# Attention core of a streaming encoder: V columns stored twice, so that one matmul serves both query halves

## The chip, the cores and the metric

One Trainium2 chip, one program on all 8 cores. The time is device microseconds of the slowest core.

## The reference

One inference step of a two-layer encoder. Layer 0 mixes tokens by a convolution, layer 1 by sliding-window attention with 32 query heads in 4 groups (a key and value head serves 8 query heads), a relative-position bias and a sink per head. Both layers end in a gated feed-forward part. The part that this case is about, cut to what matters:

```
s = einsum('bnqhgd,bnkhd->bnhgqk', qb, kb) * ATTN_SCALE + bias
p = exp(s - mx)
p = p / (sum(p, axis=-1) + exp(sink - mx))
o = einsum('bnhgqk,bnkhd->bnqhgd', p, vb)
```

A block of 64 queries of the prompt reads its own 64 keys and the 128 before them. A sequence of the sample has 32 queries, which read 128 cached keys and their own 32. Head size is 64. The step returns the new K and V rows too, the tail of each cache among them.

## The kernel before

Each core owns 1024 frames of one prompt stream, 224 frames ahead of them and two sample sequences of 32 frames: 1312 columns, with the features on the partitions in 16 chunks of 128. Stages follow one another in program order, with a barrier of all engines between many of them: conv mixer, feed-forward 0, attention, feed-forward 1. The program is a list of operations for each engine in the order in which they are written down. `Sched` derives the waits from buffers: a reader waits for the last writer, a writer for the last writer and all readers. PSUM banks are marked `excl`, which makes a reader wait for earlier readers of the bank as well. Matmuls leave out waits on their own engine (`skip_self`); VectorE and ScalarE operations do not. A VectorE operation that touches the same bank or writes the same buffer as an earlier one therefore waits on VectorE's own semaphore. Each wait is an instruction of its own (L164).

The attention stage has these steps. `attn_setup` lays out all its buffers in the one big tile RW (the trace calls everything in it RW), loads the caches `CK` and `CVI`, writes the unchanged part of the new caches from them, converts them to bf16 on GpSimd, and builds the bias table `BT`. `attn_proj_tasks` computes K, then V, then Q. V for 19 overlapping blocks of 128 frames goes to `VT` by one ScalarE copy each (256 columns: 4 groups of 64). K lies on 128 partitions with the 64 rows of each group twice.

`attn_core` goes over 76 items: 17 query blocks of the prompt by 4 groups (68 items of 64 queries), then 2 sample sequences by 4 groups (8 items of 32 queries). The 8 heads of a group are two halves of 4 heads, so a half has 256 columns in a prompt item (`NC4`) and 128 in a sample item. Buffers alternate between two sets (`k`). An item has two stages:

- `stage_a`: four matmuls (L1199, L1202: keys by queries, for each half its first 128 keys and its last 64 or 32); four VectorE additions of the bias, in the order first keys of half 0, last keys of half 0, first keys of half 1, last keys of half 1; two ScalarE exponentials, which give `PT0` (128 keys) and `PT1` (64 or 32 keys) with both halves side by side.
- `stage_b`: four matmuls for P times V (L1227) and four with a matrix of ones for the denominator (L1237), each with 64 output rows: half 0 goes to partitions 0 to 63 of a bank, half 1 to partitions 64 to 127, both in columns 0 to `NC4`. Then three VectorE operations on 128 partitions: the sink is added to the denominator, the reciprocal is taken in place (L1244), and the numerator is multiplied by it into H.

The program writes `stage_a` of item i ahead of `stage_b` of item i-1. On VectorE the order in one turn is so: four bias additions of item i, denominator, reciprocal and product of item i-1. On TensorE it is four matmuls of item i and eight of item i-1. Helper lines are L346 (`mm`), L351 (`act`), L355 (`tt`) and L370 (`cp`); DMA loads of weights run on GpSimd's queue (L385).

Of the kernel before, what the change touches and what calls it, by code (L numbers as in the profile page):

```python
# [8 lines left out]
AF = mybir.ActivationFunctionType  # L9
ALU = mybir.AluOpType  # L10
# [229 lines left out]
class Prog:  # L240
# [35 lines left out]
    def alloc(self, ctx):  # L276
        nc = self.nc
        S = self.S
# [34 lines left out]
        self.d_out = S.dma_sem("d_out")  # L313
        self.d_rs = S.dma_sem("d_rs")
        self.d_xs = [S.dma_sem(f"d_xs{i}") for i in range(4)]
        self.sq_i = 0
# [660 lines left out]
    def attn_setup(self):  # L977
        RWt = self.RWt
        RWb = RWt[:, :].bitcast(BF16)
        o = 0  # L980

        def f32(n):
            nonlocal o
            v = RWt[:, o:o + n]
            o += n
            return v

        def b16(n):
            nonlocal o
            m = (n + 1) // 2  # L990
            v = RWb[:, 2 * o:2 * o + n]
            o += m
            return v
        self.KT = b16(4 * T).rearrange("p (k t) -> p k t", k=4)
        self.VT = b16(19 * 256).rearrange("p (j f) -> p j f", j=19)
        self.BT = f32(2 * 32 * 64).rearrange("p (b h q) -> p b h q", b=2, h=32)
        self.SE = f32(16 * 64).rearrange("p (h q) -> p h q", h=16)
        self.SB0 = [f32(512) for _ in range(2)]
        self.SB1 = [f32(512) for _ in range(2)]
        self.PT0 = [b16(512) for _ in range(2)]  # L1000
        self.PT1 = [b16(512) for _ in range(2)]
        self.DEN = [f32(256) for _ in range(2)]
        self.KS = b16(4 * 2 * 160).rearrange("p (k s t) -> p k s t", k=4, s=2)
        self.VSC = b16(2 * 256).rearrange("p (s f) -> p s f", s=2)
        self.VSN = b16(2 * 256).rearrange("p (s f) -> p s f", s=2)
        self.KSTATE = f32(4 * 128).rearrange("p (k t) -> p k t", k=4)
        self.VSTATE = f32(256)
        self.KSNEW = f32(4 * 2 * 32).rearrange("p (k s t) -> p k s t", k=4, s=2)
        self.VSNEWF = f32(2 * 256).rearrange("p (s f) -> p s f", s=2)
        self.CK = f32(4 * 2 * 128).rearrange("p (k s t) -> p k s t", k=4, s=2)  # L1010
        self.CVI = f32(2 * 256).rearrange("p (s f) -> p s f", s=2)
        self.EB = f32(255)
# [17 lines left out]
        S = self.S  # L1030
# [4 lines left out]
        S.finalize([self.bCK, self.bCVI, self.bEB, self.bRB], self.d_in)  # L1035
        S.dma("sp", lambda h: h.dma_start(out=self.o_kss[:, :, :, 0:96], in_=self.CK[0:64, :, :, 32:128]), self.d_out,
              reads=[self.bCK])
        for s in range(2):
            S.dma("sp", lambda h, s=s: h.dma_start(out=self.o_vss[s, 0:96, :], in_=self.CVI[32:128, s, :]), self.d_out,
                  reads=[self.bCVI])  # L1040
        self.ts("dve", self.KMB[:, 34:35], self.pvc("hm", 0), -1.0, 30000.0, ALU.add, ALU.mult, [self.bPV], [self.bKMB])
        self.ts("dve", self.KMB[:, 0:34], self.PV[:, PVO["ind"]:PVO["ind"] + 34], self.KMB[:, 34:35], None, ALU.mult, None,
# [3 lines left out]
        self.cp("pool", self.KS[:, :, :, 0:128], self.CK[:, :, :, :], [self.bCK], [self.bKS])  # L1046
        self.cp("pool", self.VSC[:, :, :], self.CVI[:, :, :], [self.bCVI], [self.bVSC])
        self.cp("dve", self.EBB[0:32, 0:255], self.EB[0:32, :], [self.bEB], [self.bEBB])
# [21 lines left out]
    def attn_proj_tasks(self):  # L1070
# [43 lines left out]
        def run_v(s):  # L1114
            wt = self.WT[s][:, :].rearrange("p (c f) -> p c f", c=NCH)
            for j in range(19):
                t0 = 32 + 64 * j
                bi = self.bank()
                self.mm(bi, self.PS[bi][:, 0:256], [(self.H[:, c, t0:t0 + 128], wt[:, c, :]) for c in range(NCH)],
                        [self.bW[s]] + hreads(t0, t0 + 128))  # L1120
                self.act(self.VT[:, j, :], self.PS[bi][:, 0:256], AF.Copy, [self.bPS[bi]], [self.bVT[j]])
                if j == 17:
                    self.cp("dve", self.VSTATE[:, :], self.PS[bi][:, 0:256], [self.bPS[bi]], [self.bVSTATE])
                    S.dma("sp", lambda h: h.dma_start(out=self.o_vst, in_=self.VSTATE[:, :]), self.d_out, reads=[self.bVSTATE])
            for sq in range(2):
                t0 = TP + 32 * sq
                bi = self.bank()
                self.mm(bi, self.PS[bi][0:32, 0:256], [(self.H[:, c, t0:t0 + 32], wt[:, c, :]) for c in range(NCH)],
                        [self.bW[s]] + hreads(t0, t0 + 32))
                self.act(self.VSN[0:32, sq, :], self.PS[bi][0:32, 0:256], AF.Copy, [self.bPS[bi]], [self.bVSN])  # L1130
# [25 lines left out]
    def attn_core(self):  # L1156
# [4 lines left out]
        def stage_a(it, job, kvh):  # L1161
            k = it % 2
            if job[0] == "p":
# [5 lines left out]
                M1 = 64  # L1169
                v0 = self.VT[:, n, kvh * 64:(kvh + 1) * 64]  # L1170
                v1 = self.VT[0:64, n + 2, kvh * 64:(kvh + 1) * 64]
                rv = [self.bVT[n], self.bVT[n + 2]]
# [4 lines left out]
            else:  # L1177
# [5 lines left out]
                M1 = 32  # L1183
                v0 = self.VSC[:, sq, kvh * 64:(kvh + 1) * 64]
                v1 = self.VSN[0:32, sq, kvh * 64:(kvh + 1) * 64]
                rv = [self.bVSC, self.bVSN]
                rk = [self.bKS]
                qsl = [self.Y[64 * hf:64 * hf + 64, 4 * kvh:4 * kvh + 4, q0:q0 + 32] for hf in range(2)]
                m0 = 0.0
                m1 = 0.0  # L1190
            rq = []
            for c in range(4 * kvh, 4 * kvh + 4):
# [25 lines left out]
        def stage_b(cx):  # L1218
            k, kvh, nq, M1, v0, v1, rv, ocols, NC4 = (cx[x] for x in ("k", "kvh", "nq", "M1", "v0", "v1", "rv", "ocols", "NC4"))
            bo = self.bank(); bs = self.bank()  # L1220
            for half in range(2):
                for blk in range(2):
                    lhs = v0 if blk == 0 else v1
                    rhs = (self.PT0[k][:, half * NC4:(half + 1) * NC4] if blk == 0
                           else self.PT1[k][0:M1, half * NC4:(half + 1) * NC4])
                    first = (half == 0 and blk == 0)
                    S.op("pe", lambda h, lhs=lhs, rhs=rhs, half=half, blk=blk, bo=bo, NC4=NC4: h.matmul(  # L1227
                        self.PS[bo][64 * half:64 * half + 64, 0:NC4], lhsT=lhs, rhs=rhs, start=(blk == 0), stop=(blk == 1)),
                        reads=(rv + [self.bPT0[k], self.bPT1[k]]) if first else (), writes=[self.bPS[bo]] if first else (),
                        inc=(half == 1 and blk == 1), skip_self=True)  # L1230
            for half in range(2):
                for blk in range(2):
                    lhs = self.ONES[:, 0:64] if blk == 0 else self.ONES[0:M1, 0:64]
                    rhs = (self.PT0[k][:, half * NC4:(half + 1) * NC4] if blk == 0
                           else self.PT1[k][0:M1, half * NC4:(half + 1) * NC4])
                    first = (half == 0 and blk == 0)
                    S.op("pe", lambda h, lhs=lhs, rhs=rhs, half=half, blk=blk, bs=bs, NC4=NC4: h.matmul(  # L1237
                        self.PS[bs][64 * half:64 * half + 64, 0:NC4], lhsT=lhs, rhs=rhs, start=(blk == 0), stop=(blk == 1)),
                        reads=[self.bPT0[k], self.bPT1[k], self.bONES] if first else (), writes=[self.bPS[bs]] if first else (),
                        inc=(half == 1 and blk == 1), skip_self=True)  # L1240
            den = self.DEN[k][:, 0:NC4].rearrange("p (h q) -> p h q", h=4)
            self.tt("dve", den, self.PS[bs][:, 0:NC4].rearrange("p (h q) -> p h q", h=4),
                    self.SE[:, kvh * 4:(kvh + 1) * 4, 0:nq], ALU.add, [self.bPS[bs], self.bSE], [self.bDEN[k]])
# [5 lines left out]
            self.tt("dve", self.H[:, 4 * kvh:4 * kvh + 4, ocols[0]:ocols[1]],  # L1249
                    self.PS[bo][:, 0:NC4].rearrange("p (h q) -> p h q", h=4), den, ALU.mult,  # L1250
                    [self.bPS[bo], self.bDEN[k]], wb)

# [166 lines left out]
```

How the kernel before makes its waits and increments, by code:

```python
            def run(e, h):  # L161
                for waits, fn, kind in e.ops:
                    for sem, val in waits:
                        h.wait_ge(sem, val)
                    if fn is None:
                        continue
                    ins = fn(h)
                    if kind[0] == "eng":
                        if kind[1]:
                            ins.then_inc(e.sem, 1)
                    else:
                        ins.then_inc(kind[1].sem, 16)
```

The softmax here doesn't subtract the row's maximum and nothing guards it: scores larger than these inputs give would overflow.

## Time and profile before

| | us |
|---|---|
| median of the 2 runs shown | 4857.82 (4646.84 and 5068.8) |
| the profiled execution, its own time | 4638.64 |
| its span on the slowest core (core 3) | 4636.9 |
| spans of the 8 cores | 4611.2 to 4636.9 |
| attention core, first matmul of it to the first of the next stage | 336.9 (2860.03 to 3196.97) |
| of it the 68 prompt items | 305.1 |

The span is counted from the first to the last instruction of the core. The profiled execution's own time is 1.7 us above its span. The lines of the profile are those of the kernel before.

### The profile page before, as it was taken

What the parts mean: (1) busy time and instruction counts of PE and PEld (TensorE: products, weight loads), DVE (VectorE), ACT (ScalarE), POOL (GpSimd) and SP (SyncE); (2) the same over time, 40 slices, a digit from 0 to 9 for tenths busy, and PEclk for the clock granted to TensorE, in tenths of its full rate; (3) what the DMA queues carried; (4) which work ended last, traced back from release to release, by engine and by line L of the source; (5) the groups of instructions that cost most, each with busy time, mean ns of one, the idle gap of its engine ahead of it and who ended that gap; (6) DMA issues with size and microseconds to landing.
All of it is one profiled execution on the core that took longest, in us unless ns stands there. A gap on an engine that the chain in (4) does not pass through costs nothing.

```text
span 4636.9 us, 61715 instructions; the slowest of 8 cores (4611.2 to 4636.9 us)
## 1 busy us (share of the span) xinstructions
PE 3782.4 (82%) x23744; PEld 1962.5 (42%) x23744; DVE 1528.9 (33%) x2602; ACT 1010.7 (22%) x1789; POOL 437.7 (9%) x587
## 2 busy tenths in 40 slices
PE   2169999677399989999996299999829999999990
PEld 0035555333155545554553164334405555555550
DVE  0133333323533323330003602884173343440004
ACT  2221111343511111111112512222361111111110
POOL 0101001000011111111110000000001111111100
PEclk9999999888599999999998598556959999999995
DMA  8956766334398988997655433002445555456754
GB/s 154 110 68 85 90 83 83 43 42 98 130 116 110 117 110 112 117 113 74 62 58 105 141 50 46 1 1 28 71 150 71 67 67 71 64 66 63 69 51 159
DMA packets 667697, 384.22 MB, mean 83 GB/s; under 512 B 187824, under 2 KB 653648, under 8 KB 666640
## 3 DMA queue, kind: packets, MB, share of 16 engines
q0 software_dynamic: 649776, 284.18, 51.6%
q1 hardware_dynamic: 17632, 96.09, 5.9%
q8 instruction: 193, 3.16, 0.3%
q14 instruction: 96, 0.79, 0.1%
HBM read 621.46 MB, written 42.95 MB: 143 GB/s over the span
## 4 chain that ended last, share of the span: by engine, by line
PE 73%; DVE 10%; DMA 7%; issue 5%; ACT 4%; SPq 1%; DVEq 0%; ACTq 0%; POOLq 0%; POOL 0%
PE ps L346 71%; DVE RW L355 4%; ACT H L351 3%; DMA WT<-w_mod 2%; DVE RW L1244 2%; DVE RW L366 2%; DMA Y<-rs 2%; DMA WT<-w_up 1%; DVE Y L355 1%; ACT SQ L351 1%; ACT RW L351 1%; DMA CFFN<-cffn 1%; PE ps L1227 1%; DVE ST L430 1%; PE ps L1237 1%
## 5 line engine op out<-in xcount | busy, mean ns | idle before, releaser
L346 PE MATMUL ps<-H,WT 128*128 128x512 bf16 (+4 forms) x11712 | 2055.4, 337 | 228.0 <-ACT H L351 174.6
L346 PEld LDWEIGHTS ps<-H,WT 128*128 128x128 bf16 x11712 | 1063.0, 98 | 1199.6 <-issue 259.8
L359 DVE TENSOR_SCALAR RW<-RW,PV 128x128 bf16<-128x128 bf16 (+1 forms) x600 | 166.4, 277 | 1049.7 <-ACT RW L351 770.7
L346 PE MATMUL ps<-Y,WT 128*128 128x512 bf16 (+3 forms) x2400 | 448.0, 340 | 77.8 <-ACT Y L351 67.9
L346 PE MATMUL ps<-RW,WT 128*128 128x512 bf16 (+2 forms) x2592 | 466.4, 335 | 0.0
L430 DVE RECIPROCAL ST<-ST 128x512 f32<-128x512 f32 (+3 forms) x24 | 65.7, 2771 | 1152.4 <-ACT ST L351 1152.4
L351 ACT ACTIVATE RW<-ps 128x512 f32<-128x512 f32 (+6 forms) x436 | 187.5, 430 | 976.1 <-PE ps L346 967.7
L346 PE MATMUL ps<-SQ,ONES 128*128 128x512 bf16 (+3 forms) x432 | 177.2, 419 | 234.6 <-ACT SQ L351 231.6
L346 PEld LDWEIGHTS ps<-Y,WT 128*128 128x128 bf16 x2400 | 223.4, 98 | 279.3 <-issue 83.8
L346 PEld LDWEIGHTS ps<-RW,WT 128*128 128x128 bf16 x2592 | 235.3, 97 | 210.9
L366 DVE SCALAR_TENSOR_TENSOR RW<-RW,PV 128x64 f32<-128x64 f32 (+2 forms) x352 | 300.2, 853 | 37.8 <-DVE RW L362 0.9
L346 PE MATMUL ps<-RW 128*128 128x512 bf16 (+2 forms) x1984 | 280.0, 302 | 0.0
L351 ACT ACTIVATE RW<-RW 128x1282 f32<-128x1282 f32 (+2 forms) x104 | 113.1, 1094 | 510.5 <-DVE RW L366 490.7
L351 ACT ACTIVATE H<-Y,MODT,DER 128x512 bf16<-128x512 f32 (+2 forms) x320 | 180.0, 599 | 162.3 <-DVE Y L355 149.9
L346 PEld LDWEIGHTS ps<-RW 128*128 128x128 bf16 x1984 | 161.0, 97 | 119.2
L346 PEld LDWEIGHTS ps<-SQ,ONES 128*128 128x128 bf16 x432 | 43.2, 100 | 349.3 <-issue 334.0
L355 DVE TENSOR_TENSOR RW<-ps,RW 128x256 f32<-128x256 f32 (+3 forms) x380 | 140.3, 398 | 148.7 <-PE ps L1202 124.3
L351 ACT ACTIVATE H<-ps 128x512 bf16<-128x512 f32 (+2 forms) x96 | 48.8, 509 | 640.7 <-PE ps L346 640.7
L370 POOL COPY RW<-RW 128x4 f32<-128x4 f32 (+2 forms) x180 | 69.5, 386 | 1122.1 <-DVE RW L359 1064.4
L346 PE MATMUL ps<-SCB,WT 128*128 128x3 bf16 x3072 | 88.9, 165 | 99.3 <-DMA WT<-w_mod 99.3
L385 POOL DMA_DIRECT2D WT<-w_mod x96 | 109.9, 1147 | 427.9 <-PE ps L346 424.3
L355 DVE TENSOR_TENSOR Y<-RW,ST 128x512 f32<-128x512 f32 (+1 forms) x192 | 117.3, 613 | 81.4 <-ACT H L351 80.6
(70 smaller groups left out, 2146.2 us busy)
## 6 DMA issues: line engine op xcount, KB each, us to landing
WT<-w_mod POOLq DMA_DIRECT2D x96, 1024.0 KB, 12.0
WT<-w_up POOLq DMA_DIRECT2D x88, 1024.0 KB, 9.3
WT<-w_down POOLq DMA_DIRECT2D x64, 704.0 KB, 8.7
rs<-RW SPq DMA_DIRECT2D x3, 10496.0 KB, 28.7
Y<-rs SPq DMA_DIRECT2D x32, 576.0 KB, 4.3
WT<-w_in POOLq DMA_DIRECT2D x16, 1024.0 KB, 11.0
RW<-xin SPq DMA_DIRECT2D x16, 656.0 KB, 23.7
Y<-xin SPq DMA_DIRECT2D x16, 656.0 KB, 4.0
```

Of the source, the lines that this page charges most:

```text
L346: lambda h, l=l, r=r, st=(first and i == 0), sp=(last and i == n - 1): h.matmul(out_ap, lhsT=l, rhs=r, start=st, stop=sp),
L351: self.S.op("act", lambda h: h.activation(out=out, in_=in_, func=func, scale=scale, bias=bias), reads=reads, writes=writes)
L355: self.S.op(eng, lambda h: h.tensor_tensor(out=out, in0=in0, in1=in1, op=op), reads=reads, writes=writes)
L359: self.S.op(eng, lambda h: h.tensor_scalar(out=out, in0=in0, scalar1=s1, scalar2=None, op0=op0), reads=reads, writes=writes)
L366: self.S.op("dve", lambda h: h.scalar_tensor_tensor(out=out, in0=in0, scalar=scalar, in1=in1, op0=op0, op1=op1), reads=reads, writes=writes)
L370: self.S.op(eng, lambda h: h.tensor_copy(out=out, in_=in_), reads=reads, writes=writes)
L385: self.S.dma("pool", lambda h, dst=dst, srcv=srcv: h.dma_start(out=dst, in_=srcv), self.dW[s], writes=[self.bW[s]])
L430: self.S.op("dve", lambda h, a=a, b=b: h.reciprocal(out=st[:, a:b], in_=st[:, a:b]), reads=bw, writes=bw)
L1227: S.op("pe", lambda h, lhs=lhs, rhs=rhs, half=half, blk=blk, bo=bo, NC4=NC4: h.matmul(self.PS[bo][64 * half:64 * half + 64, 0:NC4], lhsT=l ...
L1237: S.op("pe", lambda h, lhs=lhs, rhs=rhs, half=half, blk=blk, bs=bs, NC4=NC4: h.matmul(self.PS[bs][64 * half:64 * half + 64, 0:NC4], lhsT=l ...
L1244: S.op("dve", lambda h, k=k, NC4=NC4: h.reciprocal(out=self.DEN[k][:, 0:NC4], in_=self.DEN[k][:, 0:NC4]), reads=[self.bDEN[k]], writes=[se ...
```

## The change

V is stored twice side by side: `VT`, `VSC` and `VSN` hold 128 columns for each group, the 64 of V and the same 64 again. A matmul with these 128 columns as weights gives the product on partitions 0 to 63 and once more on 64 to 127. `stage_b` then runs over both halves (512 columns) at once: two matmuls for P times V and two for the denominator, with 128 output rows each. Of the result, half 0 is read from partitions 0 to 63, columns 0 to 255, and half 1 from partitions 64 to 127, columns 256 to 511. The denominator addition and the final product become two VectorE operations each, one for each half. The reciprocal stays one operation.

The second matmul of each pair now contracts over all 128 rows, so rows 64 to 127 of `PT1` and the unused rows of `VSN` are set to zero at setup, and rows 32 to 63 of each `PT1` again ahead of its first sample item. The copies into `VT`, `VSC` and `VSN` are made twice. For space, `CK` and `CVI` now lie on top of `SB0` and `SB1`, and the copies out of them have a semaphore of their own, for which the first writers of `SB0` and `SB1` wait.

```
-        self.VT = b16(19 * 256).rearrange("p (j f) -> p j f", j=19)
+        self.VT = b16(19 * 512).rearrange("p (j f) -> p j f", j=19)
...
+        self.CK = self.RWt[:, self._sb0_off:self._sb0_off + 1024].rearrange("p (k s t) -> p k s t", k=4, s=2)
+        self.CVI = self.RWt[:, self._sb1_off:self._sb1_off + 512].rearrange("p (s f) -> p s f", s=2)
...
-        self.cp("pool", self.VSC[:, :, :], self.CVI[:, :, :], [self.bCVI], [self.bVSC])
+        for u in range(2):
+            self.cp("pool", self.VSC[:, :, :].rearrange("p s (k u d) -> p s k u d", k=4, u=2)[:, :, :, u, :],
+                    self.CVI[:, :, :].rearrange("p s (k d) -> p s k d", k=4), [self.bCVI], [self.bVSC])
+        for b_ in self.bSB0 + self.bSB1:
+            b_.readers.extend(self.bCK.readers + self.bCVI.readers)
+        S.op("dve", lambda h: h.memset(self.VSN[:, :, :], 0.0), writes=[self.bVSN])
+        for i in range(2):
+            S.op("dve", lambda h, i=i: h.memset(self.PT1[i][64:128, :], 0.0), writes=[self.bPT1[i]])
...
-                self.act(self.VT[:, j, :], self.PS[bi][:, 0:256], AF.Copy, [self.bPS[bi]], [self.bVT[j]])
+                for u in range(2):
+                    self.act(self.VT[:, j, :].rearrange("p (k u d) -> p k u d", k=4, u=2)[:, :, u, :],
+                             self.PS[bi][:, 0:256].rearrange("p (k d) -> p k d", k=4), AF.Copy, [self.bPS[bi]], [self.bVT[j]])
...
+            if job[0] == "s" and it < 17 * 4 + 2:
+                S.op("dve", lambda h, k=k: h.memset(self.PT1[k][32:64, :], 0.0), writes=[self.bPT1[k]])
...
+            NCOL = 2 * NC4
             bo = self.bank(); bs = self.bank()
+            self.mm(bo, self.PS[bo][:, 0:NCOL], [(v0, self.PT0[k][:, 0:NCOL]), (v1, self.PT1[k][:, 0:NCOL])],
+                    rv + [self.bPT0[k], self.bPT1[k]])
+            self.mm(bs, self.PS[bs][:, 0:NCOL], [(self.ONES[:, :], self.PT0[k][:, 0:NCOL]), (self.ONES[:, :], self.PT1[k][:, 0:NCOL])],
+                    [self.bPT0[k], self.bPT1[k], self.bONES])
             for half in range(2):
-                for blk in range(2):
...
+                ps_ = slice(64 * half, 64 * half + 64)
+                self.tt("dve", self.DEN[k][ps_, 0:NC4].rearrange("p (h q) -> p h q", h=4),
+                        self.PS[bs][ps_, half * NC4:(half + 1) * NC4].rearrange("p (h q) -> p h q", h=4),
+                        self.SE[ps_, kvh * 4:(kvh + 1) * 4, 0:nq], ALU.add, [self.bPS[bs], self.bSE], [self.bDEN[k]])
...
+            for half in range(2):
+                ps_ = slice(64 * half, 64 * half + 64)
+                self.tt("dve", self.H[ps_, 4 * kvh:4 * kvh + 4, ocols[0]:ocols[1]],
+                        self.PS[bo][ps_, half * NC4:(half + 1) * NC4].rearrange("p (h q) -> p h q", h=4),
+                        self.DEN[k][ps_, 0:NC4].rearrange("p (h q) -> p h q", h=4), ALU.mult,
+                        [self.bPS[bo], self.bDEN[k]], wb)
```

## Rows read from the trace of the kernel before

**Rows 1.** The page, 40 slices of the span: granted clock of TensorE.

```profile
PEclk9999999888599999999998598556959999999995
```

**Rows 2.** Busy time by stretch (prompt items, sample items): engines, clock, DMA share, GB/s.

```profile
2860.03:3165.17 305.14, 280.10 (x810) 98.02 (x809) 267.05 (x469) 89.73 (x135) 0.00 (x0) 0.51 0.00 1
3165.17:3196.97 31.80, 25.69 (x106) 12.23 (x105) 25.08 (x63) 7.26 (x18) 0.00 (x0) 0.50 0.00 1
```

**Rows 3.** The chain in order of time, two places of the attention core.

```profile
2898.35 1.76 DVE RW L1244
...
2913.00 1.44 PE ps L1227 x4
```

**Rows 4.** VectorE's timeline, one prompt item, from narrow windows: start, us, instructions merged.

```profile
2895.72 0.42 DVE L355 TENSOR_TENSOR H<-ps,RW 128x256 bf16<-128x256 f32 x1
2896.06 0.41 DVE L355 TENSOR_TENSOR RW<-ps,RW 128x256 f32<-128x256 f32 x1
2896.65 0.42 DVE L355 TENSOR_TENSOR RW<-ps,RW 64x256 f32<-64x256 f32 x1 [0.17 <-DVE RW L355]
2896.99 0.93 DVE L355 TENSOR_TENSOR RW<-ps,RW 128x256 f32<-128x256 f32 x2
2897.50 0.75 DVE L355 TENSOR_TENSOR RW<-ps,RW 64x256 f32<-64x256 f32 x2
2897.84 0.41 DVE L355 TENSOR_TENSOR RW<-ps,RW 128x256 f32<-128x256 f32 x1
2898.35 1.75 DVE L1244 RECIPROCAL RW<-RW 128x256 f32<-128x256 f32 x1
2900.21 0.42 DVE L355 TENSOR_TENSOR H<-ps,RW 128x256 bf16<-128x256 f32 x1
```

**Rows 5.** TensorE and ScalarE around the same item.

```profile
2897.60 1.33 ACT L351 ACTIVATE RW<-RW,KMB 128x512 bf16<-128x512 f32 x2 [3.15 <-PE ps L1237]
2899.18 1.44 PE L1227 MATMUL ps<-RW 128*64 128x256 bf16 x4 [0.30 <-ACT RW L351]
2900.55 1.47 PE L1237 MATMUL ps<-RW,ONES 128*64 128x256 bf16 x4
```

**Rows 6.** Groups of 2860 to 3196 us by form: busy, mean ns, idle before.

```profile
L355 DVE TENSOR_TENSOR RW<-ps,RW 64x256 f32<-64x256 f32 x136 | 56.7, 417 | 18.7 <-DVE RW L355 11.4
```

**Rows 7.** Weight loads of 512-column matmuls at the lower clock, start of K projection.

```profile
2661.55 0.15 PEld L346 LDWEIGHTS ps<-H,WT 128*128 128x128 bf16 x1 [0.28 <-issue]
2661.98 0.15 PEld L346 LDWEIGHTS ps<-H,WT 128*128 128x128 bf16 x1 [0.28 <-issue]
```

**Rows 8.** Idle time ahead of the reciprocals of 60 prompt items: us, times.

```profile
  DVE RW L355: 3.7, 8
```

**Rows 9.** VectorE's timeline, one sample item, bias additions of half 1.

```profile
3179.10 0.65 DVE L355 TENSOR_TENSOR RW<-ps,RW 128x128 f32<-128x128 f32 x2
3179.47 0.48 DVE L355 TENSOR_TENSOR RW<-ps,RW 32x128 f32<-32x128 f32 x2
```

**Rows 10.** Timeline, both ends of the attention core.

```profile
2866.06 0.42 DVE L355 TENSOR_TENSOR RW<-ps,RW 128x256 f32<-128x256 f32 x1 [1.92 <-PE ps L1237]
...
3194.66 0.29 DVE L355 TENSOR_TENSOR RW<-ps,RW 128x128 f32<-128x128 f32 x1 [1.14 <-PE ps L1237]
...
3196.97 9.58 PE L346 MATMUL ps<-H,WT 128*128 128x512 bf16 x32 [2.42 <-DVE H L355]
...
3208.29 3.61 PE L346 MATMUL ps<-H,WT 128*128 128x512 bf16 x16
```

**Rows 11.** Setup (timeline), and groups: V projection on ScalarE, memsets and a copy on VectorE.

```profile
2648.48 1.21 DVE L370 CAST RW<-RW 32x255 bf16<-32x255 f32 x2 [3.72 <-DMA RW<-relb]
...
L351 ACT ACTIVATE RW<-ps 128x256 bf16<-128x256 f32 x20 | 7.7, 384 | 27.0 <-PE ps L346 27.0
...
L810 DVE MEMSET RW<- 128x160 f32 x16 | 2.8, 192 | 0.0
...
L370 DVE COPY RW<-RW 128x1024 f32<-128x1024 f32 x1 | 0.7, 694 | 1.0 <-ACT RW L351 1.0
```

More of the change, by code:

```diff
@@ L314, in alloc @@
         self.d_rs = S.dma_sem("d_rs")
+        self.d_pass = S.dma_sem("d_pass")
         self.d_xs = [S.dma_sem(f"d_xs{i}") for i in range(4)]
@@ L994, in attn_setup @@
         self.KT = b16(4 * T).rearrange("p (k t) -> p k t", k=4)
-        self.VT = b16(19 * 256).rearrange("p (j f) -> p j f", j=19)
+        self.VT = b16(19 * 512).rearrange("p (j f) -> p j f", j=19)
         self.BT = f32(2 * 32 * 64).rearrange("p (b h q) -> p b h q", b=2, h=32)
         self.SE = f32(16 * 64).rearrange("p (h q) -> p h q", h=16)
+        self._sb0_off = o
         self.SB0 = [f32(512) for _ in range(2)]
+        self._sb1_off = o
         self.SB1 = [f32(512) for _ in range(2)]
@@ L1003, in attn_setup @@
         self.KS = b16(4 * 2 * 160).rearrange("p (k s t) -> p k s t", k=4, s=2)
-        self.VSC = b16(2 * 256).rearrange("p (s f) -> p s f", s=2)
-        self.VSN = b16(2 * 256).rearrange("p (s f) -> p s f", s=2)
+        self.VSC = b16(2 * 512).rearrange("p (s f) -> p s f", s=2)
+        self.VSN = b16(2 * 512).rearrange("p (s f) -> p s f", s=2)
         self.KSTATE = f32(4 * 128).rearrange("p (k t) -> p k t", k=4)
@@ L1009, in attn_setup @@
         self.VSNEWF = f32(2 * 256).rearrange("p (s f) -> p s f", s=2)
-        self.CK = f32(4 * 2 * 128).rearrange("p (k s t) -> p k s t", k=4, s=2)
-        self.CVI = f32(2 * 256).rearrange("p (s f) -> p s f", s=2)
+        self.CK = self.RWt[:, self._sb0_off:self._sb0_off + 1024].rearrange("p (k s t) -> p k s t", k=4, s=2)
+        self.CVI = self.RWt[:, self._sb1_off:self._sb1_off + 512].rearrange("p (s f) -> p s f", s=2)
         self.EB = f32(255)
@@ L1035, in attn_setup @@
         S.finalize([self.bCK, self.bCVI, self.bEB, self.bRB], self.d_in)
-        S.dma("sp", lambda h: h.dma_start(out=self.o_kss[:, :, :, 0:96], in_=self.CK[0:64, :, :, 32:128]), self.d_out,
+        S.dma("sp", lambda h: h.dma_start(out=self.o_kss[:, :, :, 0:96], in_=self.CK[0:64, :, :, 32:128]), self.d_pass,
               reads=[self.bCK])
         for s in range(2):
-            S.dma("sp", lambda h, s=s: h.dma_start(out=self.o_vss[s, 0:96, :], in_=self.CVI[32:128, s, :]), self.d_out,
+            S.dma("sp", lambda h, s=s: h.dma_start(out=self.o_vss[s, 0:96, :], in_=self.CVI[32:128, s, :]), self.d_pass,
                   reads=[self.bCVI])
+        ptag = ("dma", self.d_pass, self.d_pass.count)
+        self.bCK.readers = [t for t in self.bCK.readers if t[1] is not self.d_pass] + [ptag]
+        self.bCVI.readers = [t for t in self.bCVI.readers if t[1] is not self.d_pass] + [ptag]
         self.ts("dve", self.KMB[:, 34:35], self.pvc("hm", 0), -1.0, 30000.0, ALU.add, ALU.mult, [self.bPV], [self.bKMB])
@@ L1129, in run_v @@
                         [self.bW[s]] + hreads(t0, t0 + 32))
-                self.act(self.VSN[0:32, sq, :], self.PS[bi][0:32, 0:256], AF.Copy, [self.bPS[bi]], [self.bVSN])
+                for u in range(2):
+                    self.act(self.VSN[0:32, sq, :].rearrange("p (k u d) -> p k u d", k=4, u=2)[:, :, u, :],
+                             self.PS[bi][0:32, 0:256].rearrange("p (k d) -> p k d", k=4), AF.Copy, [self.bPS[bi]], [self.bVSN])
                 self.cp("dve", self.VSNEWF[0:32, sq, :], self.PS[bi][0:32, 0:256], [self.bPS[bi]], [self.bVSNEWF])
@@ L1169, in stage_a @@
                 M1 = 64
-                v0 = self.VT[:, n, kvh * 64:(kvh + 1) * 64]
-                v1 = self.VT[0:64, n + 2, kvh * 64:(kvh + 1) * 64]
+                v0 = self.VT[:, n, kvh * 128:(kvh + 1) * 128]
+                v1 = self.VT[:, n + 2, kvh * 128:(kvh + 1) * 128]
                 rv = [self.bVT[n], self.bVT[n + 2]]
@@ L1183, in stage_a @@
                 M1 = 32
-                v0 = self.VSC[:, sq, kvh * 64:(kvh + 1) * 64]
-                v1 = self.VSN[0:32, sq, kvh * 64:(kvh + 1) * 64]
+                v0 = self.VSC[:, sq, kvh * 128:(kvh + 1) * 128]
+                v1 = self.VSN[:, sq, kvh * 128:(kvh + 1) * 128]
                 rv = [self.bVSC, self.bVSN]
@@ L1221, in stage_b @@
             for half in range(2):
-                for blk in range(2):
[L1223 to L1240, printed above, removed]
@@ L1241, in stage_b @@
-            den = self.DEN[k][:, 0:NC4].rearrange("p (h q) -> p h q", h=4)
-            self.tt("dve", den, self.PS[bs][:, 0:NC4].rearrange("p (h q) -> p h q", h=4),
-                    self.SE[:, kvh * 4:(kvh + 1) * 4, 0:nq], ALU.add, [self.bPS[bs], self.bSE], [self.bDEN[k]])
+                ps_ = slice(64 * half, 64 * half + 64)
+                self.tt("dve", self.DEN[k][ps_, 0:NC4].rearrange("p (h q) -> p h q", h=4),
+                        self.PS[bs][ps_, half * NC4:(half + 1) * NC4].rearrange("p (h q) -> p h q", h=4),
+                        self.SE[ps_, kvh * 4:(kvh + 1) * 4, 0:nq], ALU.add, [self.bPS[bs], self.bSE], [self.bDEN[k]])
@@ L1248, in stage_b @@
                 wb += self.bufs(self.bH, c, ocols[0], ocols[1])
-            self.tt("dve", self.H[:, 4 * kvh:4 * kvh + 4, ocols[0]:ocols[1]],
-                    self.PS[bo][:, 0:NC4].rearrange("p (h q) -> p h q", h=4), den, ALU.mult,
-                    [self.bPS[bo], self.bDEN[k]], wb)
+            for half in range(2):
[4 more added lines that the diff above has]
+                        [self.bPS[bo], self.bDEN[k]], wb)
         prev = None
```

## The prediction

> **What bounds the kernel now.** I read the page first. In its clock line most of the 40 slices read 8 or 9 and a few single ones 5; three in a row, 26 to 28, read 5, 5, 6 [rows 1]. At 116 us each they are the attention core. The change works inside that dip only, so everything else of the span stays, unless something moved into it costs time (below).
>
> The second view is busy time by stretch. The 68 prompt items take 305.1 us and the 8 sample items 31.8 us. In the prompt items TensorE is busy for 280.1 us, VectorE for 267.1 and ScalarE for 89.7, at clock 0.51, which is the 1.2 GHz level [rows 2]. Two engines at 92% and 88% leave open which of them sets the pace. The chain of waits says that both do, in turns: in some items it runs through VectorE's reciprocal, in others through the matmuls of `stage_b` [rows 3].
>
> So I looked at one item operation by operation on VectorE. Starts there are 2895.72 (product of the item before), 2896.06 (first bias addition), 2896.65, 2896.99, 2897.50, 2897.84 (denominator), 2898.35 (reciprocal) and 2900.21 (next product) [rows 4]. The steps between them are 0.34, 0.59, 0.34, 0.51, 0.34, 0.51 and 1.86 us, together 4.49 us. Nothing in this ring waits for another engine. The reader is to see two kinds of step. An operation that doesn't depend on the one ahead starts 0.34 us after it, though each lasts 0.41 or 0.42 us, so they overlap. An operation that touches the same bank or buffer as the one ahead waits for VectorE's own semaphore, and starts 0.51 or 0.59 us after it. 68 items of 4.49 us are 305.3 us, and the stretch took 305.1 (its first item starts with its buffers free, and a few others are longer). VectorE's ring sets the pace, and its 12% of idle time is made of waits for itself, which other engines' work can't fill.
>
> The other path is nearly as long. The exponentials of an item start at 2897.60, its matmuls L1227 at 2899.18 and L1237 at 2900.55 for 1.47 us, so the bank for the denominator is ready at 2902.02 [rows 5]. The denominator in VectorE's next turn is due at 2897.84 + 4.49 = 2902.33, only 0.3 us later. Now and then it comes late: ahead of 8 of 60 reciprocals VectorE shows 0.46 us of idle time where the usual step has 0.10 [rows 8]. I read that as about 0.36 us lost 8 times, 2.9 us in all.
>
> **The change part by part.**
>
> *Matmuls of `stage_b`.* Eight matmuls with 256 columns (1.44 + 1.41 us from first start to last end) become four with 512 columns. Weights for such a matmul at this clock are loaded every 0.43 us [rows 7], so the four take 1.7 us, 1.1 us less. The denominator's bank is then ready 1.1 us earlier. As VectorE doesn't wait for it, this gives back only the late cases: 2.9 us, and I estimate 0.7 us more in the sample items, where the same stall is seen. At the ends there is no cover: VectorE waits 1.92 us for the first item's matmuls and 1.14 us for the last item's [rows 10]. With shorter matmuls I take 0.8 us off the first and 0.6 us off the last. Gain together: 5.0 us.
>
> *VectorE in the prompt items.* Two operations on 128 partitions by 256 become four on 64 by 256. Half the partitions make no operation shorter: additions on 64 partitions took 417 ns on average [rows 6], those on 128 took 0.41 us [rows 4]. Both new operations depend on the one ahead: the second denominator addition reads the same bank and writes the same `DEN`, and the second product reads the same bank and writes the same chunks of H. Each is so a step with a wait. Such a step took 0.51 us twice in the ring, and 0.59 us once [rows 4]. The step of 0.59 follows the first addition of an item, whose successor must wait for ScalarE's reads of `SB1` as well. The new ones wait for VectorE alone, so I take 0.51. The low bound is a step without a wait, 0.34, the high one 0.59. For 68 items: 68 x 2 x 0.51 = 69.4 us (low 46.2, high 80.2).
>
> What happens behind the second product can't be read off, because no VectorE operation of this stage starts at partition 64. The next bias addition follows it without a wait on VectorE. I keep the 0.34 us step of today; the bound above is a step with a wait, 0.17 us more for each of 76 items, 12.9 us, and below there is nothing to gain, as the next addition can't overlap more than its like does.
>
> *VectorE in the sample items.* The step between dependent additions of 128 columns is 3179.47 - 3179.10 = 0.37 us [rows 9]. Two more in each of 8 items: 5.9 us (low 3.2, with 0.17 us less for each as in the prompt items; high 7.2, with 0.08 more). I take it as wholly exposed, since TensorE's work there shrinks too. Zeroing `PT1` ahead of two sample items adds two operations: a memset of 160 columns took 192 ns [rows 11], with a step's wait 0.35 us each, 0.7 us.
>
> *Setup.* The three memsets stand ahead of a cast that waits 3.72 us for the DMA of `relb` [rows 11]. With 0.69 us for the 1024-column copy [rows 11] as the bound of the largest, and 0.2 to 0.7 for the other two, they fit under that wait. Uncovered they would cost 1 to 2 us. The second copy into `VSC` on GpSimd is ahead of the load of `w_v`, which is used some 48 us later. The passes of the cache to the output are issued at the same place; only their semaphore differs, and the first addition of the core, 200 us later, waits for them, long after they landed.
>
> *V projection.* ScalarE makes two copies for each block. One took 384 ns, and it was idle for 27.0 us between 20 of them, 1.35 us each [rows 11]. A second copy with its wait (0.38 + 0.2 us) fits. TensorE has eight banks to go round and doesn't wait. Cost nothing; if ScalarE fell behind, at most 20 x 0.2 us.
>
> *Does TensorE become the bound?* Its part of a turn would be 1.3 us of `stage_a`, 0.3 us of wait for ScalarE, and 1.7 us: 3.3 us against VectorE's 5.5. No.
>
> *The sum.* 69.4 + 5.9 + 0.7 - 5.0 = +71.0 us. The profiled execution took 4638.64 us, so 4709.6; I forecast 4710 us, 1.5% more. Of the two runs shown one took 4646.84, 8 us more; the median of 4857.82 is the middle between it and the other of 5068.8, and so 219 us above the execution that I sum against. Less than 2% (93 us here, so up to 4731) is about what a measurement of this kernel can't tell from no change.
>
> Two pages speak to the dependent step. The Trainium skill, VectorE: DVE Perf Modes, section The DRAIN you can't avoid, says that a semaphore after each operation costs nothing extra, since the pipe empties between operations anyway. This trace differs: 0.34 us without the wait and 0.51 with it [rows 4]. By that rule each new operation would cost its bare duration of 0.42, and the first term would be 57 us.
>
> **The rivals.**
>
> (a) *The jump to partition 64 holds the next operation.* If the first bias addition may not overlap the product of the upper half, the 0.34 us step becomes 0.42 to 0.51: 76 x 0.08 to 0.17 = 6 to 13 us more, 4716 to 4723. Against it speaks nothing in the trace; for it, nothing either. The Trainium skill, the same page, section Two Vector instructions with no wait between them, states such a rule: an operation that starts in another group of 32 partitions than the last one did is held until all earlier ones have finished. No run here shows it so far.
>
> (b) *Only busy time counts.* If the waits of VectorE on itself can shrink when the ring gets longer, each new operation costs 0.34 us: 46.2 + 3.2 + 0.7 - 5.0 = +45, 4684. For it: 12% idle [rows 2]. Against it: the 0.51 us steps recur at the same place.
>
> (c) *Slower by more than 2%: every change of start partition costs a full hand-over.* There are four in an item: into and out of the upper half, for the denominator and for the product. If each costs 0.17 us over the forecast, the 76 items grow by 76 x 0.68 = 52 us, and the time is about 4762, 2.7% more. It passes 2% from 21 / (76 x 4) = 0.07 us for each of the four. For it: no such operation exists in the trace of before. Against it: three of the four have a wait in front already, in which such a cost could hide.
>
> (d) *TensorE's relief is a gain.* The chain of waits names the eight matmuls in some items [rows 3], and a reader may expect 1.1 us back in each. For 68 items that is 75 us, which would about cancel the VectorE term: near 4640. Against it: TensorE finishes 0.3 us before VectorE asks. To be faster by 2% VectorE's additions would have to vanish too. The clock belongs here: with less to do TensorE may be granted 1.2 GHz a little longer or shorter behind the core. Today the first 32 matmuls of the next stage take 9.58 us, where 16 take 3.61 later [rows 10], 2.4 us lost; I put 3 us on either side.
>
> **How the numbers follow.** The forecast has 0.55, (a) 0.2, (b) 0.1, (c) 0.1, (d) with its result within 2% 0.03, faster by more than 2% 0.02. The range reaches down to (b), 4684, and up to all high bounds at once: 80.2 + 12.9 + 7.2 + 0.7 - 5.0 = +96, with 3 us for the clock 4738. It leaves out (c), (d) and the rest, 0.15. Of the range a part lies over 4731, and with (c) that gives slower 0.13; faster 0.02; within 2% 0.85.
>
> **What would show it.** In the profile after, VectorE's turn in a prompt item should be about 5.5 us, with two more 64x256 operations for each item and steps of 0.51 us behind their partners; 0.34 us from the last product to the next addition (0.42 or more for (a)). TensorE should be busy for less of the stretch (four matmuls of 0.43 us), with its waits for ScalarE grown, and the stalls ahead of the reciprocal should be gone. The chain should run through VectorE alone. The stretch of the core should be near 408 us, and setup, V projection and the stages behind should be as before. The prediction is wrong if the new operations' steps differ from 0.51 us, if the matmuls take longer than 0.43 us each so that VectorE waits again, or if the time changes outside the core.

## The result, and the profile after

The changed kernel is slower: ratio 1.0198, 95% interval 1.018 to 1.0217, over undisturbed executions of both (the quickest took 4727.6 us, the quickest of before 4634.3). The interval has 2% inside it, so whether the change costs more or less than that can't be told. On any chip some executions show a lower clock and take some per cent longer, in both kernels (the profile of e8 below is of such a one), which is why the medians of all runs (4976.6 and 4818.2) say less than this ratio. The profiled execution of after has a span of 4728.2 us, 91 us more than that of before. The forecast was +71. It stands at 4710 us because it was added to the profiled execution of 4638.64 us; the median of all runs of after lies far above it and above its range.

First the attention core by stretch, prompt items and sample items, with the columns as in [rows 2].

```profile
2868.40:3254.10 385.70, 215.93 (x544) 60.73 (x552) 333.82 (x610) 91.05 (x137) 0.00 (x0) 0.50 0.00 1
3254.10:3289.32 35.22, 13.27 (x56) 5.97 (x58) 28.05 (x77) 5.91 (x16) 0.21 (x1) 0.50 0.00 0
```

The prompt items take 385.7 us against 305.1, the sample items 35.2 against 31.8, together 84.0 more. TensorE's busy time fell from 280.1 to 215.9 us, VectorE's rose from 267.1 to 333.8. The four wide matmuls of an item take 1.86 us (below) where 1.7 was forecast. TensorE's relief was worth little, as VectorE sets the pace.

Now one turn of VectorE, from narrow windows, to be laid beside [rows 4].

```profile
2930.69 0.94 DVE L356 TENSOR_TENSOR RW<-ps,RW 64x256 f32<-64x256 f32 x2
2931.20 0.43 DVE L356 TENSOR_TENSOR RW<-ps,RW 64x256 f32<-64x256 f32 x1
2931.73 1.75 DVE L1250 RECIPROCAL RW<-RW 128x256 f32<-128x256 f32 x1
2933.59 0.42 DVE L356 TENSOR_TENSOR H<-ps,RW 64x256 bf16<-64x256 f32 x1
2934.11 0.43 DVE L356 TENSOR_TENSOR H<-ps,RW 64x256 bf16<-64x256 f32 x1
2934.57 0.42 DVE L356 TENSOR_TENSOR RW<-ps,RW 128x256 f32<-128x256 f32 x1
```

From start to start: denominator of half 0 to half 1 0.51 us, to the reciprocal 0.53, to the product of half 0 1.86, to half 1 0.52, and to the next bias addition 0.46. The last of these was 0.34 before [rows 4]. The turn, from one reciprocal to the next, is 5.67 us against 4.49, and 68 x 5.67 = 385.6 us is the stretch of 385.7.

The chain of waits of after doesn't run through VectorE alone as I expected. A piece of it:

```profile
2935.51 0.42 DVE RW L356
...
2936.75 0.71 ACT RW L352
...
2937.70 1.86 PE ps L347 x4
2939.56 0.32 PE ps L1218
2939.89 0.36 PE ps L1221
2940.25 0.42 DVE RW L356
```

It reads as if the bias addition at 2940.25 had waited for the matmul that ends in that moment. By the program it can't have: TensorE works one item ahead, and that matmul belongs to the item after. The two times agree by chance. In e1 and e3 below they no longer agree.

A rougher measure of the core that can be had for all cores is the time from the first to the last load of `w_o`, which are issued on either side of it:

```profile
L386 POOL DMA_DIRECT2D WT<-w_o x8: 1140/1141/1149, 2838.0 to 3378.9; - x8
```

On this core it is 540.9 us. As the mean of the 8 cores it is 458.2 us before and 541.0 after, +82.8. The other stages, measured the same way between loads, differ by about 2 us at most, but for the first feed-forward stage (first load of `w_up` to first of `w_down`): 1023.3 before and 1031.1 after. Its code is unchanged. Below, "core" means this mean between the loads of `w_o`.

### The profile page after: what moved, and what is told of

It is laid out like the page before. It is cut to its first block, busy times and chain, and to the rows that moved or that the text cites. A ratio compares the mean times of both kernels' runs of the same rounds, so it can differ in the third digit from the quotient of the medians.

```text
span 4728.2 us, 61099 instructions; the slowest of 8 cores (4701.7 to 4728.2 us)
## 1 busy us (share of the span) xinstructions
PE 3674.7 (78%) x23076; PEld 1919.0 (41%) x23440; DVE 1601.6 (34%) x2759; ACT 1018.5 (22%) x1810; POOL 438.5 (9%) x588
## 4 chain that ended last, share of the span: by engine, by line
PE 70%; DVE 9%; DMA 9%; issue 6%; ACT 5%; SPq 1%; DVEq 0%; ACTq 0%; POOL 0%; POOLq 0%
PE ps L347 69%; DVE RW L356 4%; DMA WT<-w_up 3%; ACT H L352 3%; DMA WT<-w_mod 2%; DVE RW L367 2%; ACT RW L352 2%; DMA Y<-rs 2%; DVE Y L356 1%; ACT SQ L352 1%; DMA CFFN<-cffn 1%; DVE ST L431 1%; DVE RW L1250 1%; SPq L700 0%; PE ps L1221 0%
## 5 line engine op out<-in xcount | busy, mean ns | idle before, releaser
L347 PE MATMUL ps<-H,WT 128*128 128x512 bf16 (+3 forms) x11490 | 2031.7, 336 | 261.9 <-issue 128.1
L347 PE MATMUL ps<-RW 128*128 128x512 bf16 (+2 forms) x2099 | 349.6, 321 | 188.2 <-ACT RW L352 170.2
L352 ACT ACTIVATE RW<-ps 128x512 f32<-128x512 f32 (+4 forms) x457 | 195.2, 427 | 981.5 <-PE ps L347 970.9
L347 PE MATMUL ps<-SQ,ONES 128*128 128x512 bf16 (+2 forms) x374 | 155.2, 426 | 229.4 <-ACT SQ L352 227.9
L347 PEld LDWEIGHTS ps<-RW 128*128 128x128 bf16 x2136 | 171.3, 97 | 323.1 <-issue 203.8
L356 DVE TENSOR_TENSOR RW<-ps,RW 128x256 f32<-128x256 f32 (+3 forms) x456 | 172.0, 402 | 157.3 <-PE ps L1221 124.0
L352 ACT ACTIVATE RW<-RW,KMB 128x512 bf16<-128x512 f32 (+1 forms) x136 | 90.8, 714 | 290.4 <-DVE RW L356 290.4
```

Of the source, the lines that this page charges most:

```text
L347: lambda h, l=l, r=r, st=(first and i == 0), sp=(last and i == n - 1): h.matmul(out_ap, lhsT=l, rhs=r, start=st, stop=sp),
L352: self.S.op("act", lambda h: h.activation(out=out, in_=in_, func=func, scale=scale, bias=bias), reads=reads, writes=writes)
L356: self.S.op(eng, lambda h: h.tensor_tensor(out=out, in0=in0, in1=in1, op=op), reads=reads, writes=writes)
```

## The experiments

**E1: the split alone.** On the kernel before, only VectorE's two operations are split.

```
-            self.tt("dve", den, self.PS[bs][:, 0:NC4]...
+            for half in range(2):
+                ps_ = slice(64 * half, 64 * half + 64)
+                self.tt("dve", self.DEN[k][ps_, 0:NC4]..., self.PS[bs][ps_, 0:NC4]..., self.SE[ps_, ...]...
...
(the product likewise)
```

> The kernel before, with its eight narrow matmuls and single V columns, and only the denominator addition and the final product split into an operation for partitions 0 to 63 and one for 64 to 127. Theory A (VectorE's ring sets the pace, the split is the whole cost): the turn of a prompt item becomes 5.66 us as in the changed kernel (4.49 + 0.51 + 0.52 + 0.14 for the two steps behind the upper halves), the core grows by about 85 us from 336.9, and the time is 1.8 to 2.0% above before. Rival B (part of the cost comes from the wide matmuls, the longer setup or the V copies): clearly less, 1.3% or less.

Its profile has the core at 543.8 us, 85.6 more than before. There is no interval for its ratio. Its two quickest executions took 4756.8 and 4762.9 us, and the eight quickest of the kernel before on the same chip 4664.5 on average, so it is about 2.0% slower. TensorE's timeline:

```profile
2942.57 1.44 PE L1227 MATMUL ps<-RW 128*64 128x256 bf16 x4 [1.56 <-ACT RW L351]
2943.94 1.47 PE L1237 MATMUL ps<-RW,ONES 128*64 128x256 bf16 x4
2945.34 0.39 PE L1199 MATMUL ps<-Y,RW 64*128 64x256 bf16 x1
2945.66 0.42 PE L1202 MATMUL ps<-Y,RW 64*64 64x256 bf16 x1
```

and VectorE's in the same turn:

```profile
2942.27 1.75 DVE L1246 RECIPROCAL RW<-RW 128x256 f32<-128x256 f32 x1
2944.13 0.95 DVE L355 TENSOR_TENSOR H<-ps,RW 64x256 bf16<-64x256 f32 x2
2945.11 0.42 DVE L355 TENSOR_TENSOR RW<-ps,RW 128x256 f32<-128x256 f32 x1
2945.70 2.13 DVE L355 TENSOR_TENSOR RW<-ps,RW 64x256 f32<-64x256 f32 x5 [0.17 <-DVE RW L355]
2947.94 1.75 DVE L1246 RECIPROCAL RW<-RW 128x256 f32<-128x256 f32 x1
```

The turn is 2947.94 - 2942.27 = 5.67 us, the same as after, though TensorE works 1 us longer per item. The bias addition starts at 2945.11, a whole microsecond ahead of the matmul's end at 2946.08 that the chain of after put before it. So the split of VectorE's operations by itself costs the core all of the 82.8 us, and 2.8 more.

**E2: the wide matmuls alone.** All of the change, with VectorE's operations whole again (they leave out half 1, whose result lies in the columns behind `NC4`).

```
-            for half in range(2):
-                ps_ = slice(64 * half, 64 * half + 64)
...
+            den = self.DEN[k][:, 0:NC4].rearrange("p (h q) -> p h q", h=4)
+            self.tt("dve", den, self.PS[bs][:, 0:NC4]...
```

> The changed kernel with the denominator addition and the product as single operations on 128 partitions and columns 0 to NC4, as before; the results of half 1 are left wrong, all else (double V columns, wide matmuls, zeroing, aliases, second copies) stays. Theory A: the turn is 4.49 us again with no late items, so the core takes 330 to 333 us against 336.9, and the time is 0.1% below before, 4632. Rival B (setup, V copies, wide matmuls or the moved buffers cost the 8 us that the core doesn't explain): 0.1 to 0.3% above before, with the extra time outside the core.

Ratio 0.9995 (0.9949 to 1.0041); the core is 453.4 us, 4.8 less than before. VectorE's reciprocals start at 2939.92, 2944.41 and 2948.90, turns of 4.49 us. In the core the wide matmuls cost nothing. Of the 4.8 us only a part is TensorE's relief: e5 below has the narrow matmuls of before, and its core is already 2.5 us shorter.

**E3: both halves on the lower partitions.** The changed kernel with one edit in each of the two loops.

```
-                ps_ = slice(64 * half, 64 * half + 64)
+                ps_ = slice(0, 64)
```

> The changed kernel with both operations of each pair on partitions 0 to 63 (the upper half of the result is left out; DEN's upper rows are set to one once). Same number of operations, same sizes, same waits, but no operation starts at partition 64. Theory A1 (a start at another partition holds the operation behind it): the step from the last product to the next bias addition goes from 0.46 back to 0.34 us, the one from the denominator to the reciprocal from 0.53 to 0.51, the turn from 5.66 to 5.53, the core is 9 to 11 us shorter than in the changed kernel, 1.75% above before. Rival A2 (the 0.46 us come from the two waits or from the half size, not from the partition): turn 5.66 as in the changed kernel, 2.0%.

Ratio 1.0155 (1.0091 to 1.022); core 530.2 us, 10.8 less than after. From narrow windows:

```profile
2945.16 0.42 DVE L356 TENSOR_TENSOR H<-ps,RW 64x256 bf16<-64x256 f32 x1
2945.68 0.42 DVE L356 TENSOR_TENSOR H<-ps,RW 64x256 bf16<-64x256 f32 x1
2946.03 0.41 DVE L356 TENSOR_TENSOR RW<-ps,RW 128x256 f32<-128x256 f32 x1
```

Inside the pair the step is 0.52 us as after, but the next addition follows after 0.35 instead of 0.46. The turn is 5.52. With nothing changed in the loop but the start partition, 0.15 us per item are gone: the hold is real, and it is the partition that causes it. This is what the Trainium skill, VectorE: DVE Perf Modes, section Two Vector instructions with no wait between them, says; the trace agrees, with 0.46 against 0.35 us.

**E4: no wait inside the pairs.** The second operation of each pair is issued without waits (they share no element), and everything behind it waits for the pair as before.

```
+                if half == 0:
+                    self.tt("dve", o_, i_, s_, ALU.add, [self.bPS[bs], self.bSE], [self.bDEN[k]])
+                else:
+                    self.ride(lambda h, ...: h.tensor_tensor(out=o_, in0=i_, in1=s_, op=ALU.add), ...)
```

> The changed kernel, with the second operation of each pair issued without a wait on VectorE (the two touch different partitions and columns, so nothing orders them). Theory A1 (own semaphore costs 0.17 us, but a start at partition 64 holds the operation until the one ahead is done): the steps inside the pairs go from 0.51 and 0.52 to 0.43 to 0.46, the turn from 5.66 to 5.5, 1.7 to 1.8% above before. Rival A2 (no hold): both steps become 0.34, the turn 5.32, 1.5%. Rival A3 (a semaphore costs nothing, the pipe empties anyway): nothing changes, 2.0%.

Ratio 1.019 (1.012 to 1.026), too wide to tell; the core does: 530.5 us, 10.5 less than after, with turns of 5.52 us.

```profile
2943.88 0.42 DVE L356 TENSOR_TENSOR H<-ps,RW 64x256 bf16<-64x256 f32 x1
2944.32 0.43 DVE L1278 TENSOR_TENSOR H<-ps,RW 64x256 bf16<-64x256 f32 x1
2944.78 0.42 DVE L356 TENSOR_TENSOR RW<-ps,RW 128x256 f32<-128x256 f32 x1
```

The step inside the pair is 0.44 us: less than with the wait (0.52), more than the 0.34 of two operations on the same partitions [rows 4]. So a wait on the own engine costs 0.08 us over the hold, and 0.17 where there is no hold. That a wait costs nothing (A3) is refuted, and with it, for this kernel, the rule of the Trainium skill, VectorE: DVE Perf Modes, section The DRAIN you can't avoid, that a semaphore costs nothing extra: here it is 0.08 to 0.17 us a wait.

**E5: setup and copies alone.** The changed kernel with the old `stage_b` on the first 64 of each 128 columns (`v0 = self.VT[:, n, kvh * 128:kvh * 128 + 64]`).

> The changed kernel with stage_b of the kernel before: V is stored twice, the zeroing, the moved buffers, the second copies and the additional semaphore are all there, but the matmuls are the eight narrow ones (first 64 of each 128 columns) and VectorE's operations are whole. Theory A: ratio 1.000, stages outside the core as before, core 458 us between the loads of w_o or 1 us more for the two memsets ahead of the sample items. Rival B: 1.002, with the time in the first feed-forward stage.

Ratio 1.0025 (0.9992 to 1.0059), which can't be told from no change, and first feed-forward stage 1030.8. The core is 455.7 us where 458 was expected: 2.5 us less than before, with the matmuls and the VectorE operations of before.

Single turns show where they are. In the kernel before, 8 of the 67 turns between reciprocals of prompt items are long, 4.84 to 4.86 us instead of 4.49. The first of them is the turn behind the reciprocal at 2898.35 [rows 4]:

```profile
2902.33 0.41 DVE L355 TENSOR_TENSOR RW<-ps,RW 128x256 f32<-128x256 f32 x1
2903.19 1.75 DVE L1244 RECIPROCAL RW<-RW 128x256 f32<-128x256 f32 x1 [0.46 <-DVE RW L355]
```

The denominator addition starts at 2902.33, exactly when it is due, so its bank wasn't late. The extra 0.35 us stand between it and the reciprocal. Such a turn comes every eighth time. In e5 no turn between prompt items is as long as 4.84 us, and from the first to the last reciprocal of the prompt items it takes 301.1 us where before takes 303.4. E2 takes 300.9, so in the prompt items the wide matmuls give only 0.1 to 0.2 us. What causes the long turns, and why they go when only buffers and copies change, is open.

**E7 and e10: both kernels again, on two other chips.**

> The kernel before once more, unchanged, for its stages on this chip. Theory A (the first feed-forward stage, whose code is the same in all kernels, differs by chip and execution): from the first load of w_up to the first of w_down about 1040 us, as in the other kernels on this chip, against 1023.3 in the first profile of before. Rival B (the longer stage comes from the changes): 1023 again.

> The changed kernel once more, unchanged, for its ratio and its stages on one chip with the kernel before. Theory A (the whole difference is the core, 82.8 us between the profiles' stages): ratio 1.0178, or 1.0175 to 1.0185, and the first feed-forward stage as long as in the kernels beside it. Rival B (some 8 us more from outside the core belong to the change): ratio 1.0198.

The core measured 458.1 us in the kernel before (e7) and 541.1 in the changed one (e10), +83.0, as in the first profiles. E7 and e10 ran on different chips, so they aren't the pair on one chip that was meant. The first feed-forward stage took 1047.8 us in the one and 1044.4 in the other. Over all profiles but that of e8 it lay between 1023 and 1048, and the order has nothing to do with the kernel. Part of what varies there are TensorE's waits for loads of `w_up`, 36.4 to 47.7 us on the cores looked at. There is no interval for e10. Its two quickest executions took 4745.8 and 4754.9 us, and the eight quickest of before beside it 4660.2 on average, so it is about 1.9% slower. That lies between 1.78% (A) and 1.98% (B) and decides nothing.

**E8 and e11: the other way to relieve TensorE.** On the kernel before, the loops over `blk` and `half` in `stage_b` change places, so neighbouring matmuls write to different partitions.

```
-            for half in range(2):
-                for blk in range(2):
+            for blk in range(2):
+                for half in range(2):
```

> The kernel before, with the four matmuls for P times V and the four for the denominator each in the order first keys half 0, first keys half 1, last keys half 0, last keys half 1, so that neighbours write to different partitions. VectorE is untouched. If neighbours then overlap, the eight matmuls take 1.4 to 2 us instead of 2.85. Theory A (VectorE's ring sets the pace): only the late items and the two ends come back, 3 to 5 us, ratio 0.999, the turn stays 4.49. Rival B (TensorE sets the pace in the items where the chain names it): 20 us or more, ratio 0.995.

> The kernel before with the interleaved order of the eight matmuls once more, for a profile with all cores at the same clock. Matmuls overlap (four in 0.78 us, as with the merged additions), VectorE's turn stays 4.49 us. Theory A: 3 to 5 us gained in the core (453 to 455 against 458), ratio 0.999. Rival B: 20 us.

E11 is the kernel of e8 once more, and the numbers are those of its profile:

```profile
2935.90 0.78 PE L1227 MATMUL ps<-RW 128*64 128x256 bf16 x4 [1.94 <-ACT RW L351]
2936.61 0.78 PE L1237 MATMUL ps<-RW,ONES 128*64 128x256 bf16 x4
...
2939.28 1.75 DVE L1244 RECIPROCAL RW<-RW 128x256 f32<-128x256 f32 x1
```

Eight matmuls take 1.5 us instead of 2.85 [rows 5], less than the four wide ones. The core is 455.2 us, 3.0 less. The reciprocal before that one starts at 2934.79, 4.49 us earlier: VectorE's ring again.

The expectation was that the late items come back, and they don't. The idle time ahead of e11's first 60 reciprocals reads as it does in [rows 8]:

```profile
L1244 DVE RECIPROCAL RW<-RW x60: 1752/1753/1754, 2880.6 to 3147.9; 128x256 f32<-128x256 f32 x60
  DVE RW L355: 3.7, 8
```

With the eight matmuls 1.3 us shorter the same 8 turns of 4.84 us are there, so TensorE isn't their cause. From the first to the last reciprocal of the prompt items e11 takes 303.0 us (before 303.4); the rest of the 3.0 us lies at the two ends and in the sample items.

**E6: fewer operations on VectorE.** On the kernel before, the two bias additions of a half become one of 512 columns in prompt items.

```
-                kt1 = [self.KT[64 * hf:64 * hf + 64, kvh, q0:q0 + 64] for hf in range(2)]
+                kt1 = [self.KT[64 * hf:64 * hf + 64, kvh, q0:q0 + 128] for hf in range(2)]
...
+                self.tt("dve", self.SBW[k][:, :, half * NC4:(half + 1) * NC4]...,
+                        self.PS[bx[half]][:, 0:2 * NC4].rearrange("p (b h q) -> p b h q", b=2, h=4), self.BT[:, :, hs:hs + 4, 0:nq], ALU.add,
```

> The kernel before; in the prompt items the four bias additions of 256 columns become two of 512 columns (first and last keys of a half together; the last keys are padded to 128 rows, whose upper half isn't used). Theory A: the ring loses two operations and the waits on VectorE: from 4.49 to about 3.95 us (0.6 + 0.6 instead of 1.78); TensorE and ScalarE then set the pace at 4.2 to 4.5, as their path was 0.3 us short of VectorE's. Gain 0 to 20 us, ratio 0.996 to 1.0. Rival B (VectorE still alone): 37 us, 0.992.

Ratio 0.9967 (0.9931 to 1.0002), core 455.1 us. VectorE has time now and waits for TensorE:

```profile
2943.25 0.42 DVE L355 TENSOR_TENSOR RW<-ps,RW 128x256 f32<-128x256 f32 x1 [0.27 <-PE ps L1246]
2943.78 1.75 DVE L1253 RECIPROCAL RW<-RW 128x256 f32<-128x256 f32 x1
...
2947.72 0.42 DVE L355 TENSOR_TENSOR RW<-ps,RW 128x256 f32<-128x256 f32 x1 [0.27 <-PE ps L1246]
2948.25 1.75 DVE L1253 RECIPROCAL RW<-RW 128x256 f32<-128x256 f32 x1
```

The turn is 4.47 us here. Elsewhere turns of 4.83 us with a wait and of 4.11 us without one alternate, with the same mean. TensorE's path does set it, as theory A said of what comes next; e9, which shortens that path, shows it.

**E9: both.** The edits of e6 and e8 together.

> Both edits of the two kernels before together. Theory A: the turn follows VectorE's ring to 3.95 us, the core is 68 x 0.54 + 3 = 40 us shorter than before, ratio 0.991, faster than both kernels of the case. Rival B (matmuls in that order don't overlap): no more than with the merged additions alone.

Ratio 0.9915 (0.9886 to 0.9943), core 428.8 us, 29.4 less than before and 112 less than after.

```profile
2932.23 1.75 DVE L1253 RECIPROCAL RW<-RW 128x256 f32<-128x256 f32 x1
...
2936.34 1.75 DVE L1253 RECIPROCAL RW<-RW 128x256 f32<-128x256 f32 x1
```

The turn is 4.11 us, 0.38 less than before where 0.54 was expected. The additions of 512 columns are longer than I took them to be: in the turn shown the two with the denominator take 1.81 us, and the denominator alone 0.41, so 1.40 us for the two where 1.2 was expected. This kernel is faster than both, by 0.85% than the kernel before.

## Why the prediction fell short

The forecast was 4709.6 us from 4638.64, +71.0, with 0.85 for a change within 2%. The measured ratio of 1.0198 is +91.8 us on that base; against the changed kernel's own profile (4729.8 us) it is +91.2. This is inside the range, whose upper end was 4738, but the forecast ratio of 1.0153 lies outside the measured interval, and the sum is some 20 us short: 11.8 us in the core and about 9 outside it. The 0.85 for less than 2% can't be judged, as the interval has 2% inside it.

*What bounds the kernel* was read rightly: VectorE's ring of 4.49 us, which e1, e2 and e11 show by taking the parts one at a time.

*The split, 69.4 us.* The steps inside the pairs were taken as 0.51 and measured 0.51 and 0.52. This was right.

*The step that failed* is the sentence on what happens behind the second product, "I keep the 0.34 us step of today". It measured 0.46. The addition behind a start at partition 64 is held until the product, which lasts 0.43 us, has ended. Together with 0.02 more ahead of the reciprocal and 0.01 inside the second pair that is 0.15 us in each of 68 items, 10.2 us, and e3, which changes nothing in the loop but the partition, gives back 10.8 of the core. It was rival (a), at 6 to 13 us, with a chance of 0.2. I had no row for it and chose the row of operations that all start at partition 0; that choice was the mistake, as the operation behind the jump was exactly what that row didn't have.

*The sample items, 5.9 + 0.7 us.* The sample stretch grew by 3.4 us as a whole [rows 2], but it is cut by TensorE's matmuls and has the end of the core in it, so the two terms aren't measured by themselves.

*The relief of TensorE, 5.0 us.* That e2 measured 4.8 is luck. The sum had 2.9 us for 8 late prompt items and 0.7 for late sample items, put down to TensorE. The 8 long turns aren't TensorE's: the denominator addition in one of them starts when it is due, e11 keeps all 8 with much shorter matmuls, e1 has 8 turns of 6.02 to 6.04 us instead of 5.67, although its ring is 1.2 us longer and TensorE's path is not, and e5 has none with the narrow matmuls. What TensorE's relief is worth is the difference of e2 and e5, 2.3 us, or e11's 3.0. E1's core is only 2.8 us longer than that of after, and more than half of this, 1.5 us, is that after has 2 such long turns and not 8 (from first to last reciprocal of the prompt items 382.2 us in e1 and 380.7 in after).

*Core in all.* 71.0 forecast, 82.8 measured. For the split alone 75.3 stood in the sum and e1 measured 85.6: 10.3 more, which is the hold. For all else -4.3 stood there (0.7 for the memsets, 5.0 of relief), and it was 82.8 - 85.6 = -2.8.

*Setup and V projection at nothing*: the stages of e2 and e5 outside the core show no cost beyond the spread of the first feed-forward stage. The memset of `VSN` took 0.91 us (0.69 was given as its bound) and the two of `PT1` 1.02, under the DMA wait, which was still there with 1.85 us.

*What stays open.* 82.8 us are 1.79% of 4638.64, and the ratio stands for 91.8 us, by its interval 83 to 101. So some 9 us (0 to 18) lie outside the core. In the profiles they stand in the first feed-forward stage (+7.8), where the kernel before itself varied by 24 us between two profiles. The intervals of e2 (up to 1.0041) and e5 (up to 1.0059) are too wide to exclude them. Whether they are chance or belong to the change isn't settled.

Rival (b), only busy time counts, fell: 0.51 us steps, not 0.34. Rival (c), a full hand-over at four jumps, fell: of the four only the one without a wait in front costs more than 0.02 us. Rival (d), that TensorE's relief is a gain of 75 us, fell: it was 2 to 3 us.

## What to carry to other kernels

When two engines look equally busy, write down one turn of each, start to start: the one whose steps add up to the turn sets the pace, and work taken from the other gave 2 to 3 us here, at the ends of the loop. Fewer matmuls that cost additional vector operations are a bad trade in such a loop, for half the partitions take as long as all; an order in which neighbouring matmuls write to different partitions gave the same relief here for nothing. A chain of waits in a loop of fixed turn can name a releaser that only ended at the right moment, so check it against the program's order. Before late turns are put down to another engine, look which operation the idle time stands in front of, and whether the one that needs that engine's result was late at all.

## What the runs showed of the hardware

- VectorE, 256 columns: steps of 0.34 us on the same partitions without a wait, 0.44 to 0.46 where the start partition jumps between 0 and 64, 0.51 to 0.53 with a wait on its own semaphore (0.59 behind the first bias addition of an item).
- An addition on 64 partitions took 417 ns, one on 128 partitions 409 to 415 ns.
- Four matmuls of 128x64 weights and 256 columns took 1.44 us when neighbours wrote to the same partitions, and 0.78 us when they alternated between lower and upper half, at a granted clock of 0.50.
- In the kernel before and in e11 every eighth turn of VectorE was 0.35 us longer with no other engine late. In e1 such a gap came every sixth or seventh turn, and in e5 none did. The cause is open.
